# Prompt attention: six small units first, then large query tiles alternate with small ones

## The chip, the core and the metric

The kernel runs on one core of a Trainium2 chip. The metric is the device time of one execution in microseconds (us), the median of several runs. The profile comes from one further execution; its times count from the start of its span.

## The reference: what is computed

One layer of a hybrid decoder for a prompt of 512 tokens and 8 samples of 4 tokens that share all weights. After a modulated norm and one input projection, three groups of heads read the same input: A (sparse attention with three branches), B (pooling) and C (attention over keys chosen by an indexer). Their outputs are gated, projected and added to the input. The change touches only group A for the prompt: eight query heads of 128 columns, two key heads. For each query head and each block of queries:

```python
s_c = einsum('btkgd,bnkd->btkgn', qg, kc) * scale + bias     # compressed keys
p_c = masked_softmax(s_c, rel_c >= 0);  o_c = einsum(..., p_c, vc)
s_s = einsum('bktgd,bktnsd->bktgns', qt, k_s) * scale + bias # selected blocks
s_w = einsum('btkgd,bskd->btkgs', qg, kw) * scale + bias     # sliding window
o = g[:, :, 0] * o_c + g[:, :, 1] * o_s + g[:, :, 2] * o_w   # gates per head
```

Queries are normalised by an RMS norm. A query sees only keys that are not later than itself, so a query tile i of 128 (i = 0 to 3) works on 128 x (i + 1) keys.

## The kernel before, in words

The program runs in stages: compressed keys of the samples and the modulation, the input projection with its weights in a split of two parts, the prompt attention (the stage of this change), the sample attention, the output projection. Engines talk through semaphores; each has its own in-order queue, written out by hand.

**Units.** The prompt attention is a list `units` (L659). A unit is one head and one query tile: 32 A units in the order of the tile, all eight heads of tile 0 first, then tile 1, 2, 3; then 16 C units. A unit of tile i has i + 1 key tiles; this text calls tiles 0 and 1 small, 2 and 3 large, and says "one-tile" to "four-tile" unit. The queries are not normalised when they are written: the keys' bias is multiplied by the query's deviation instead, and the exponential's scale carries the inverse.

**What one unit does, engine by engine**, with u its place in the list:

- POOL, `unit_bias(u)` (L1295 to L1311): multiplies the bias of the head by the query deviation into one of two buffers `ub`. It waits for the scores of unit u - 2 (`q_s`). The bias comes from `biasE`, loaded before the stage for heads 0 to 2 of tile 0, or from `bias`, loaded in four pieces at the start of the stage.
- PE, `qk(u)` (L1767 to L1779): three products of the queries with the compressed, selected and window keys, into banks 6, 0 and 1. It waits for the scores of unit u - 1, which free those banks.
- DVE, `scores(u)` (L2573): adds the bias and takes the row maximum, three passes (L2405) and a small one (L2588, which raises `q_s`). It waits for `ub` and `qk`.
- ACT, `exps(u)` (L2316, L2324): three exponentials with row sums.
- DVE, `norm(u)` (L2827): reciprocals, gates, and a scaling of the three parts (L2839).
- PE, `turn_p(u)` (L1781, L1793 to L1796): transposes of the probabilities into banks 3, 4 and 5. It waits until the copies of unit u - 1 have emptied those banks.
- ACT, `take_slc(u)` (L2327, L2332) and DVE, `take_win(u)` (L2842, L2850, L2851): copies of the transposed probabilities to `PTP`.
- PE, `pv(u)` (L1799, L1812 to L1816): products with the values. DVE, `gated(u)` (L2853, L2859): the product with the SiLU gate in `mix`.

**The order on each queue** is a loop over steps n, in which the engines work on different units:

```python
PE:  qk(n); turn_p(n - 2); pv(n - 3)
DVE: scores(n); norm(n - 1); take_win(n - 2); gated(n - 3)
ACT: exps(n); take_slc(n - 2)
POOL: unit_bias(u), in the order of the list
```

**Loads at the start.** When the projection ends, SP issues on one queue (L1096 to L1104): the first piece of `bias`, the gate tiles of A (`mix`), then the second, third and fourth piece, then the other gates. Piece i serves the key offsets that query tile i adds, so a unit of tile i needs pieces 0 to i. `at_sem` holds the semaphore of each piece (`at_in`, `w1q_in2`, `w1q_in3`, `wa_in0`). After unit 24 POOL waits for its output DMAs and drains (L1320 to L1326), so that SP may reuse buffers. SP's loads for the sample stage wait until the products of the last A unit have been issued (`q_ps`, L1129).

Of the kernel before, what the change touches and what calls it, by code (L numbers as in the profile page):

```python
# [42 lines left out]
QT = T // P  # L43
# [8 lines left out]
AH, KVH, G = 8, 2, 4  # L52
CH = 4
# [139 lines left out]
def build(nc, I, O):  # L193
# [3 lines left out]
    with ExitStack() as ctx:  # L197
# [17 lines left out]
        def region(start):  # L215

            pos = [start]

            def place(name, rows, words, dt=F32):
                t = sb(name, rows, words, dt, at=pos[0])  # L220
                pos[0] += 4 * (-(-words // 8) * 8)
                assert pos[0] <= 229344, (name, pos[0])
                return t
            return place, pos
# [106 lines left out]
        pq, _ = region(iq_at)  # L331
# [12 lines left out]
        smp, _ = region(base_free)  # L344
# [8 lines left out]
        keep, _ = region(free_at + 12 * 1024)  # L353
# [34 lines left out]
        second, _ = region(big0 + 4 * KD * TT)  # L388
# [42 lines left out]
        ou, _ = region(base_free)  # L431
# [131 lines left out]
        at_sem, at_need = (at_in, w1q_in[2], w1q_in[3], wa_in[0]), (16, 48, 48, 32 * (3 * D // 512) + 16)  # L563
# [3 lines left out]
        def v3(tensor, pattern, /, **k):  # L567
            return tensor[:, :].rearrange(pattern, **k)
# [87 lines left out]
        bins = [j for j in range(njobs) if jobs[j][0] == "bsil"]  # L656
        last_bsil = bins[-1]
        norms_ahead = sum(j < bins[0] for j in normT)
        units = [("A", i, h) for i in range(QT) for h in range(AH)] + [("C", i, h) for i in range(QT) for h in range(CH)]  # L659
        NUA = QT * AH  # L660


# [172 lines left out]
        for p in range(3, NPOS):  # L835
            if p in ada_slots:
                n = ada_slots.index(p)
# [338 lines left out]
        def _(pool):  # L1176
# [67 lines left out]
            for j, (kind, b, t, c) in enumerate(jobs):  # L1244
# [5 lines left out]
                if kind in SIL_AT:  # L1250
                    n, blk = silj.index(j), SIL_AT[kind] + b
# [13 lines left out]
                if j in staged:  # L1265
                    n = staged.index(j)
# [13 lines left out]
                else:  # L1280
                    pool.wait_ge(m_free, j + 1)
                    v = 0 if kind == "vslc" else 1
                    src = vnat3[:, t, v * CW:(v + 1) * CW] if t < QT else vN[:, v * CW:(v + 1) * CW]
# [8 lines left out]
            b3 = v3(bias, "p (h j) -> p h j", h=12)  # L1292
            bE = v3(biasE, "p (h j) -> p h j", h=3)

            def unit_bias(u):  # L1295

                grp, i, h = units[u]
                nk, off, n = P * (i + 1), 384 - P * i, h if grp == "A" else AH + h
                if u == 0:
                    pool.wait_ge(late_in, 96)  # L1300
                if u == 3:
                    pool.wait_ge(at_sem[0], at_need[0])
                elif grp == "A" and h == 0 and i > 0:
                    pool.wait_ge(at_sem[i], at_need[i])
                if grp == "A" and i == 0:
                    pool.wait_ge(m_free, idx_of[("aq", h, 0)] + 1)
                if u >= 2:
                    pool.wait_ge(q_s, u - 1)
                src = bE[:, h, :] if u < 3 else b3[:, n, off:off + nk]
                std = q_std[:, 4 * n + i:4 * n + i + 1]  # L1310
                nc.gpsimd.tensor_scalar(ub[u % 2][:, 0:nk], src, std, None, ALU.mult).then_inc(q_b, 1)  # L1311

            pool.wait_ge(m_done, njobs)
            for u in range(len(units)):
                unit_bias(u)
                if u == 8:
                    pool.wait_ge(pl_c, 2)
                    out(O["b_pool_p"][0, 0], prw[1:16, 0:512])
                elif 9 <= u < 9 + DB:
                    b = u - 9  # L1320
                    out(O["b_pool_s"][0, b, 11:15, :], prw[DT * b:DT * b + DT, 512:1024])
                elif u == 24:
                    for i in range(4):
                        pool.wait_ge(st_out[i], 16 * len(range(i, len(staged), 4)))
                    pool.wait_ge(d_out, 16 * outs)
                    pool.drain().then_inc(ph_pool, 1)  # L1326
# [1069 lines left out]
        def _(v):  # L2396
# [276 lines left out]
            for j, (kind, b, t, c) in enumerate(jobs):  # L2673
# [27 lines left out]
                if j in ix_slot:  # L2701
                    s = ix_slot[j]
                    i = s[1]
                    nk = P * (i + 1)
                    if s[0] == "dots":
                        _, i, h, n = s
# [25 lines left out]
                if j in staged_set:  # L2732
                    n = staged.index(j)
                    if n >= 4:
                        v.wait_ge(st_out[n % 4], 16 * (n // 4))
                        i = staged[n - 4]
# [24 lines left out]
                elif kind in ("vslc", "vwin"):  # L2761
                    x = 0 if kind == "vslc" else CW
                    V.tensor_copy(vnat3[:, t, x:x + CW] if t < QT else vN[:, x:x + CW], bk[0:w, 0:CW]).then_inc(m_free, 1)
                else:
# [4 lines left out]
                    elif kind in ("cq", "aq"):  # L2769
                        n = normT.index(j)  # L2770
# [29 lines left out]
                    else:  # L2800
                        n = silj.index(j)
# [51 lines left out]
            def gated(u):  # L2853
                grp, i, h = units[u]
                v.wait_ge(q_o, u + 1)
                if (i, h) == (0, 0):
                    v.wait_ge(mx_in if grp == "A" else mxc_in, 16)
                m = mix3[:, h if grp == "A" else 12 + h, P * i:P * (i + 1)]
                V.tensor_tensor(m, bank[(7, 2)[u % 2]][:, 0:P], m, ALU.mult).then_inc(q_m, 1)  # L2859

            NU = len(units)
            for n in range(NU + 3):
                if 1 <= n < NU:
                    scores(n)
                if 0 <= n - 1 < NU:
                    norm(n - 1)
                if 0 <= n - 2 < NU:
                    take_win(n - 2)
                if 0 <= n - 3 < NU:
                    gated(n - 3)  # L2870
# [131 lines left out]
```

## Time and profile before

| what | us |
|---|---|
| median of 3 runs | 1864.53 (1857.13 to 1872.62) |
| the profiled execution | 1857.9 |
| its span, first to last instruction | 1856.2 |
| PE busy | 1701.7 (92% of the span) |
| DVE busy | 1054.5 (57%) |
| ACT busy | 670.9 (36%) |
| POOL busy | 258.4 (14%) |

The prompt attention takes the stretch from about 1213 to 1396 us of the span; its A units lie between 1213 and 1347. The busy share of a whole span is an average over stages with different limits, so this stage has to be read by itself. PEclk is the clock that TensorE was granted, 1.00 being 2.4 GHz and 0.50 being 1.2 GHz. A wait in brackets at a row's end is idle time of that engine ahead of the row, and what ended it.

### The profile page before, as it was taken

The numbers are of one execution on the slowest core, as the hardware profiler recorded it, in microseconds if no ns is written. First come the engines' busy times: TensorE is split into PE (matmuls) and PEld (weight loads), VectorE is DVE, ScalarE is ACT, GpSimd is POOL, SyncE is SP. The second block draws the span as 40 slices with busy tenths as digits, with TensorE's granted clock in tenths as the row PEclk, the third lists the DMA queues.
The fourth block names the chain that finished last, engine by engine and source line by source line (L and its number), as shares of the span: only waits on it lengthen the run. The fifth ranks groups of instructions, "written<-read, shape, count | busy, mean of one in ns | idle before, by whom it ended". The sixth has DMA issues, their size and how long they took to land.

```text
span 1856.2 us, 35417 instructions
## 1 busy us (share of the span) xinstructions
PE 1701.7 (92%) x13621; PEld 1494.8 (81%) x13621; DVE 1054.5 (57%) x2136; ACT 670.9 (36%) x1351; POOL 258.4 (14%) x427
## 2 busy tenths in 40 slices
PE   5899989999899989999999999999987777589997
PEld 3788878889898878898999999977754444389996
DVE  4666586556443566444476899869883533152331
ACT  3455565555713222233213221245444433240110
POOL 1000000000001001333000000023330155600000
PEclk9999999999899999999999999969999888789998
DMA  9987886996522322466562333280046697834330
GB/s 229 268 220 222 225 216 180 292 270 193 148 74 68 107 63 88 127 191 209 155 194 69 86 81 95 76 278 3 11 127 193 177 340 226 225 115 139 121 112 26
DMA packets 284019, 289.47 MB, mean 156 GB/s; under 512 B 33478, under 2 KB 246327, under 8 KB 282302
## 3 DMA queue, kind: packets, MB, share of 16 engines
q1 hardware_dynamic: 243553, 214.15, 41.0%
q0 software_dynamic: 18320, 56.77, 9.2%
q10 hardware_dynamic: 21978, 16.30, 3.3%
q8 instruction: 108, 1.77, 0.4%
q14 instruction: 60, 0.48, 0.1%
HBM read 271.87 MB, written 28.08 MB: 162 GB/s over the span
## 4 chain that ended last, share of the span: by engine, by line
PE 74%; DMA 5%; DVE 5%; issue 5%; ACT 3%; SPq 3%; ACTq 1%; POOLq 1%; POOL 1%; DVEq 0%
PE bank L1704 6%; PE bank L1706 6%; PE bank L1705 6%; PE bank L1454 4%; PE bank L1453 4%; PE bank L1455 4%; PE bank L2002 4%; PE bank L2004 4%; PE bank L2003 3%; PE bank L1748 3%; PE bank L1749 3%; PE bank L1750 3%; PE bank L1431 3%; PE bank L1404 2%; DMA kn<-in_cache_a_kv_dram 1%
## 5 line engine op out<-in xcount | busy, mean ns | idle before, releaser
L1704 PE MATMUL bank<-h_lo,hw_hi 128*128 128x272 f32 x1024 | 304.8, 298 | 1.7 <-DVE hw_lo L2671 0.9
L1706 PE MATMUL bank<-h_hi,hw_hi 128*128 128x272 f32 x1024 | 296.2, 289 | 0.0
L1705 PE MATMUL bank<-h_hi,hw_lo 128*128 128x272 f32 x1024 | 294.6, 288 | 0.0
L1453 PE MATMUL bank<-w1hi,xl 128*128 128x256 f32 x768 | 225.8, 294 | 6.1 <-DVE hraw L2502 3.7
L1454 PE MATMUL bank<-w1lo,xh 128*128 128x256 f32 x768 | 217.9, 284 | 0.0
L1455 PE MATMUL bank<-w1hi,xh 128*128 128x256 f32 x768 | 217.6, 283 | 0.0
L1704 PEld LDWEIGHTS bank<-h_lo,hw_hi 128*128 128x128 f32 x1024 | 192.8, 188 | 13.8 <-issue 12.2
L1705 PEld LDWEIGHTS bank<-h_hi,hw_lo 128*128 128x128 f32 x1024 | 193.3, 189 | 1.1 <-issue 1.0
L1706 PEld LDWEIGHTS bank<-h_hi,hw_hi 128*128 128x128 f32 x1024 | 192.6, 188 | 0.0
L2454 DVE TENSOR_TENSOR xd<-bank,xd 128x256 f32<-128x256 f32 (+1 forms) x256 | 90.2, 413 | 143.9 <-ACT xd L2076 143.3
L2671 DVE TENSOR_TENSOR hw_lo<-hw_raw,hw_hi 128x1024 fp32r<-128x1024 f32 x64 | 78.1, 1222 | 139.3 <-ACT hw_hi L2215 131.8
L2002 PE MATMUL bank<-mix_lo,wo_hi 128*128 128x272 f32 x512 | 150.4, 294 | 5.8 <-DVE mix_lo L2941 5.8
L1453 PEld LDWEIGHTS bank<-w1hi,xl 128*128 128x128 f32 x768 | 147.5, 192 | 8.3 <-issue 6.7
L2004 PE MATMUL bank<-mix_hi,wo_hi 128*128 128x272 f32 x512 | 149.0, 291 | 0.0
L2003 PE MATMUL bank<-mix_hi,wo_lo 128*128 128x272 f32 x512 | 148.2, 289 | 0.0
L1454 PEld LDWEIGHTS bank<-w1lo,xh 128*128 128x128 f32 x768 | 147.7, 192 | 0.4
L1455 PEld LDWEIGHTS bank<-w1hi,xh 128*128 128x128 f32 x768 | 147.5, 192 | 0.0
L1748 PE MATMUL bank<-pw_hi,h_lo 128*128 128x256 f32 x448 | 131.0, 292 | 0.0
L1749 PE MATMUL bank<-pw_lo,h_hi 128*128 128x256 f32 x448 | 128.1, 286 | 0.0
L1750 PE MATMUL bank<-pw_hi,h_hi 128*128 128x256 f32 x448 | 127.2, 284 | 0.0
L2459 DVE TENSOR_TENSOR xl<-xd,xh 128x512 fp32r<-128x512 f32 (+1 forms) x192 | 120.8, 684 | 2.2
L2081 ACT CAST xh<-xd 128x512 fp32r<-128x512 f32 (+1 forms) x192 | 113.3, 618 | 16.8 <-DVE xd L2454 14.2
(434 smaller groups left out, 3530.4 us busy)
## 6 DMA issues: line engine op xcount, KB each, us to landing
wa<-in_w_ada_dram SPq DMA_DIRECT2D x48, 1024.0 KB, 7.8
hw_raw<-in_w_in_dram SPq DMA_DIRECT2D x64, 512.0 KB, 4.0
xnat<-in_cache_a_kv_dram SPq DMA_DIRECT2D x248, 128.0 KB, 6.8
pw_raw<-in_w_in_dram SPq DMA_DIRECT2D x16, 1024.0 KB, 7.1
wo<-in_w_out_dram SPq DMA_DIRECT2D x8, 2048.0 KB, 11.6
vr<-in_cache_a_kv_dram POOLq DMA_DIRECT2D x96, 128.0 KB, 5.7
w1c<-in_a_cmp_w_dram SPq DMA_DIRECT2D x16, 512.0 KB, 6.5
kn<-in_cache_a_kv_dram SPq DMA_DIRECT2D x64, 128.0 KB, 3.0
```

Of the source, the lines that this page charges most:

```text
L1453: mm(o, lo, wh, start=at, stop=False, skip_group_check=True)
L1454: mm(o, hi, wl, start=False, stop=False, skip_group_check=True)
L1455: last = mm(o, hi, wh, start=False, stop=end, skip_group_check=True)
L1704: mm(o, wh, hl[:, k, tc], start=(k == 0), stop=False)
L1705: mm(o, wl, hh[:, k, tc], start=False, stop=False)
L1706: last = mm(o, wh, hh[:, k, tc], start=False, stop=(k == KD - 1))
L1748: mm(o, hl[:, k, tc], wh, start=(k == 0), stop=False)
L1749: mm(o, hh[:, k, tc], wl, start=False, stop=False)
L1750: last = mm(o, hh[:, k, tc], wh, start=False, stop=(k == KD - 1))
L2002: mm(o, wh[:, k, :], ml[:, k, cols], start=(k == 0), stop=False)
L2003: mm(o, wl[:, k, :], mh[:, k, cols], start=False, stop=False)
L2004: last = mm(o, wh[:, k, :], mh[:, k, cols], start=False, stop=(k == KD - 1))
```

## The change

The list of units is built in another order, and what hung on the old order is written anew. The first six units are heads 0 and 1 of tile 0, head 0 of tile 1, heads 2 and 3 of tile 0, head 1 of tile 1. Then large and small units alternate: the large ones are tile 3 (all heads), then tile 2; the small ones are the four heads left of tile 0, then the six left of tile 1. After ten pairs the small ones are used up, and six units of tile 2 follow alone. The C units come last, as before. POOL waits for the pieces of `bias` at the unit that first needs them: pieces 0 and 1 at unit 2, pieces 2 and 3 at unit 6. `biasE` serves units 0 and 1 only.

```diff
-        units = [("A", i, h) for i in range(QT) for h in range(AH)] + [("C", i, h) for i in range(QT) for h in range(CH)]
+        small = [("A", i, h) for i in (0, 1) for h in range(AH)]
+        large = [("A", i, h) for i in (3, 2) for h in range(AH)]
+        units = small[0:2] + [("A", 1, 0)] + small[2:4] + [("A", 1, 1)]
+        small = [u for u in small if u not in units]
+        while large:
+            units += large[0:1] + small[0:1]
+            large, small = large[1:], small[1:]
+        units += [("C", i, h) for i in range(QT) for h in range(CH)]
+        tiles_ready = [max(i for _, i, _ in units[0:n + 1]) + 1 for n in range(len(units))]
...
-                if u == 3:
-                    pool.wait_ge(at_sem[0], at_need[0])
-                elif grp == "A" and h == 0 and i > 0:
-                    pool.wait_ge(at_sem[i], at_need[i])
-                if grp == "A" and i == 0:
+                for x in range(0 if u == 2 else tiles_ready[u - 1] if u > 2 else QT, tiles_ready[u]):
+                    pool.wait_ge(at_sem[x], at_need[x])
+                if grp == "A":
                     pool.wait_ge(m_free, idx_of[("aq", h, 0)] + 1)
...
-                src = bE[:, h, :] if u < 3 else b3[:, n, off:off + nk]
+                src = bE[:, h, :] if u < 2 else b3[:, n, off:off + nk]
...
-                if (i, h) == (0, 0):
+                if u == 0 or u == NUA:
                     v.wait_ge(mx_in if grp == "A" else mxc_in, 16)
```

POOL at the start of the stage, before: `ub` are the two buffers of scaled bias, and 128x128 to 128x512 is a unit of one to four tiles.

```order
251 L1311 TENSOR_SCALAR ub_244<-biasE,q_std 128x128 [waits m_free,late_in,m_done]
252 L1311 TENSOR_SCALAR ub_245<-biasE,q_std 128x128 [waits m_free]
253 L1311 TENSOR_SCALAR ub_244<-biasE,q_std 128x128 [waits q_s,m_free]
254 L1311 TENSOR_SCALAR ub_245<-bias,q_std 128x128 [waits q_s,m_free,at_in]
255 L1311 TENSOR_SCALAR ub_244<-bias,q_std 128x128 [waits q_s,m_free]
256 L1311 TENSOR_SCALAR ub_245<-bias,q_std 128x128 [waits q_s,m_free]
257 L1311 TENSOR_SCALAR ub_244<-bias,q_std 128x128 [waits q_s,m_free]
258 L1311 TENSOR_SCALAR ub_245<-bias,q_std 128x128 [waits q_s,m_free]
259 L1311 TENSOR_SCALAR ub_244<-bias,q_std 128x256 [waits q_s,w1q_in2]
```

The same place on POOL now:

```order
251 L1317 TENSOR_SCALAR ub_244<-biasE,q_std 128x128 [waits m_free,late_in,m_done]
252 L1317 TENSOR_SCALAR ub_245<-biasE,q_std 128x128 [waits m_free]
253 L1317 TENSOR_SCALAR ub_244<-bias,q_std 128x256 [waits m_free,q_s,w1q_in2,at_in]
254 L1317 TENSOR_SCALAR ub_245<-bias,q_std 128x128 [waits q_s,m_free]
255 L1317 TENSOR_SCALAR ub_244<-bias,q_std 128x128 [waits q_s,m_free]
256 L1317 TENSOR_SCALAR ub_245<-bias,q_std 128x256 [waits q_s,m_free]
257 L1317 TENSOR_SCALAR ub_244<-bias,q_std 128x512 [waits m_free,q_s,wa_in0,w1q_in3]
258 L1317 TENSOR_SCALAR ub_245<-bias,q_std 128x128 [waits q_s,m_free]
259 L1317 TENSOR_SCALAR ub_244<-bias,q_std 128x512 [waits q_s,m_free]
```

The wait for the second piece (`w1q_in2`) moved from the ninth unit to the third, and those for the third and fourth piece to the seventh.

PE inside the run of four-tile units, before: `SP` are scores and probabilities, `PTP` their transposes; the first row is a query product, the fourth begins the transposes, the eighth the value products.

```order
8319 L1775 MATMUL bank<-kcP,aqT 128x31 [waits q_s]
8320 L1776 MATMUL bank<-kslcT,aqT 128x512
8321 L1777 MATMUL bank<-kwinT,aqT 128x512
8322 L1793 MATMUL bank<-con,SP_150 128x128 [waits q_td,q_ta,q_p]
8323 L1793 MATMUL bank<-con,SP_150 128x128 x3
8324 L1794 MATMUL bank<-con,SP_150 31x128
8325 L1796 MATMUL bank<-con,SP_150 128x128 x4
8326 L1812 MATMUL bank<-PTP_153,vcP 128x128 [waits q_m,q_td,q_ta]
8327 L1814 MATMUL bank<-PTP_153,vnat 128x128 x4
8328 L1816 MATMUL bank<-PTP_153,vnat 128x128 x4
```

PE now, a step with the query product of a one-tile unit:

```order
8142 L1781 MATMUL bank<-kcP,aqT 128x7 [waits q_s]
8143 L1782 MATMUL bank<-kslcT,aqT 128x128
8144 L1783 MATMUL bank<-kwinT,aqT 128x128
8145 L1799 MATMUL bank<-con,SP_150 128x128 [waits q_td,q_ta,q_p]
8146 L1800 MATMUL bank<-con,SP_150 7x128
8147 L1802 MATMUL bank<-con,SP_150 128x128
8148 L1818 MATMUL bank<-PTP_153,vcP 128x128 [waits q_m,q_td,q_ta]
8149 L1820 MATMUL bank<-PTP_153,vnat 128x128 x4
8150 L1822 MATMUL bank<-PTP_153,vnat 128x128 x4
8151 L1781 MATMUL bank<-kcP,aqT 128x31 [waits q_s]
```

In this step the query product and the transposes are small and the value products large; in the next it is the other way round. The semaphores that each of them waits for are the same.

ACT now, around two large units (128x31 marks the exponentials of a four-tile unit, `PTP` the copies that `turn_p` of the next unit waits for):

```order
812 L2330 ACTIVATE SP_152,as__155<-SP_152,as__155,q_inv 128x31 [waits q_s]
813 L2330 ACTIVATE SP_152,as__155<-SP_152,as__155,q_inv 128x512 x2
814 L2338 COPY PTP_153<-bank 128x512 [waits q_o,q_t]
815 L2330 ACTIVATE SP_150,as__155<-SP_150,as__155,q_inv 128x7 [waits q_s]
816 L2330 ACTIVATE SP_150,as__155<-SP_150,as__155,q_inv 128x128 x2
817 L2338 COPY PTP_154<-bank 128x128 [waits q_o,q_t]
818 L2330 ACTIVATE SP_151,as__155<-SP_151,as__155,q_inv 128x31 [waits q_s]
```

The copy of one large unit stands behind the exponentials of the next large one, with the small unit's between the two copies.

## Rows read from the trace of the kernel before

**Rows 1.** Windows: length; busy PE, PEld, DVE, ACT, POOL; PEclk; DMA share; GB/s.
```profile
1221.00:1241.00 20.00, 19.98 (x80) 16.29 (x79) 14.43 (x91) 9.46 (x42) 5.29 (x8) 0.50 1.08 366
1252.20:1265.70 13.50, 12.92 (x82) 10.07 (x83) 12.68 (x65) 7.72 (x29) 5.70 (x9) 1.00 0.08 24
1265.70:1298.50 32.80, 31.80 (x195) 23.75 (x195) 30.63 (x129) 17.04 (x57) 10.44 (x9) 1.00 0.01 2
1313.00:1339.60 26.60, 25.68 (x155) 18.74 (x154) 24.16 (x84) 12.81 (x36) 9.61 (x7) 1.00 0.00 1
1370.00:1390.00 20.00, 15.46 (x76) 9.17 (x76) 18.42 (x60) 8.92 (x22) 8.74 (x6) 1.00 0.00 1
1355.00:1370.00 15.00, 12.41 (x56) 8.71 (x55) 11.66 (x51) 5.05 (x18) 6.17 (x6) 0.77 0.59 183
```

**Rows 2.** Timeline, four-tile units: start, us, engine, line, operation, shape, idle before.
```profile
1327.93 0.29 PEld L1812 LDWEIGHTS bank<-PTP,vcP 31*128 31x128 f32 x2 [0.17 <-issue]
...
1328.89 0.41 ACT L2324 ACTIVATE SP<-SP,as__155,q_inv 128x31 f32<-128x31 f32 x1 [2.75 <-DVE as__155 L2588]
...
1330.13 0.30 PEld L1775 LDWEIGHTS bank<-kcP,aqT 128*128 128x128 f32 x2
...
1330.89 0.56 ACT L2332 COPY PTP<-bank 128x512 f32<-128x512 f32 x1
...
1332.48 0.20 DVE L2405 CUSTOM_DVE_ANT_0 SP<-bank,ub 128x31 f32<-128x31 f32 x1 [0.43 <-issue]
...
1333.25 0.29 PEld L1812 LDWEIGHTS bank<-PTP,vcP 31*128 31x128 f32 x2 [0.17 <-issue]
...
1334.21 0.41 ACT L2324 ACTIVATE SP<-SP,as__155,q_inv 128x31 f32<-128x31 f32 x1 [2.75 <-DVE as__155 L2588]
```

**Rows 3.** Timeline, the first step with a C unit behind the four-tile units.
```profile
1346.86 0.57 ACT L2332 COPY PTP<-bank 128x512 f32<-128x512 f32 x1
...
1347.52 0.63 PE L1793 MATMUL bank<-con,SP 128*128 128x128 f32 x4 [0.94 <-ACT PTP L2332]
```

**Rows 4.** Timeline, third scores and a two-tile bias product.
```profile
1220.42 0.16 DVE L2405 CUSTOM_DVE_ANT_0 SP<-bank,ub 128x7 f32<-128x7 f32 x1
...
1239.54 0.92 POOL L1311 TENSOR_SCALAR ub<-bias,q_std 128x256 f32<-128x256 f32 x1 [2.26 <-DVE as__155 L2588]
```

**Rows 5.** Tile bias, second piece: issue and landing; all four; the mix load.
```profile
L1098 SPq DMA_DIRECT2D bias<-bias_repeated x1: 568/568/568, 1214.6 to 1214.6; - x1
...
DMA to landing us min/median/max: 11.6/11.6/11.6
...
DMA to landing us min/median/max: 4.9/11.5/13.7
...
mix<-mixed SPq DMA_DIRECT2D x1, 2176.0 KB, 9.8
```

**Rows 6.** Tile bias, fourth piece: issue and landing.
```profile
L1098 SPq DMA_DIRECT2D bias<-bias_repeated x1: 4060/4060/4060, 1221.0 to 1221.0; - x1
...
DMA to landing us min/median/max: 11.3/11.3/11.3
```

**Rows 7.** Timeline of PE, one step of one-tile units.
```profile
1225.54 0.43 PE L1775 MATMUL bank<-kcP,aqT 128*128 128x7 f32 x2
...
1226.82 0.42 PE L1793 MATMUL bank<-con,SP 128*128 128x128 f32 x1
...
1227.60 0.79 PE L1812 MATMUL bank<-PTP,vcP 7*128 7x128 f32 x2
...
1229.33 0.43 PE L1775 MATMUL bank<-kcP,aqT 128*128 128x7 f32 x2
```

**Rows 8.** Timeline, a three-tile bias product and POOL's drain after unit 24.
```profile
1294.02 1.24 POOL L1311 TENSOR_SCALAR ub<-bias,q_std 128x384 f32<-128x384 f32 x1 [2.98 <-DVE as__155 L2588]
...
1310.35 3.10 POOL L1311 TENSOR_SCALAR ub<-bias,q_std 128x512 f32<-128x512 f32 x2 [10.06 <-issue]
...
1311.94 0.20 DVE L2405 CUSTOM_DVE_ANT_0 SP<-bank,ub 128x31 f32<-128x31 f32 x1 [1.72 <-POOL ub L1311]
```

## The prediction

> **What bounds the kernel now.** The change touches one stage, the prompt attention of head group A, so I read that stage first by stretches [rows 1], then one step of it instruction by instruction [rows 2, 3], then its start [rows 4 to 7].
>
> The reader is to see in [rows 1] that no engine has much to spare. In the stretch of four-tile units (26.60 us, five units, 5.32 us each) PE is busy 25.68 us and DVE 24.16; with three tiles (32.80 us, eight units, 4.10 each) 31.80 and 30.63; with two (13.50 us, four units, 3.38 each) 12.92 and 12.68. The one-tile units run at a granted clock of 0.50, which is 1.2 GHz, with PE busy 19.98 of 20.00 us; one takes 1229.33 - 1225.54 = 3.79 us [rows 7].
>
> So mixing large and small units can gain only what the small ones lose today. The engines' own work in a pair bounds it from below. DVE's busy time per unit is 24.16/5 = 4.83 (four tiles), 30.63/8 = 3.83 (three), 12.68/4 = 3.17 (two), and 14.43/20 of 3.79 = 2.73 (one).
>
> The second bound is a chain that passes from engine to engine. I read it in the four-tile stretch [rows 2]. Every step n queues on PE qk(n), turn_p(n-2), pv(n-3); on ACT exps(n), take_slc(n-2); and turn_p of a unit waits for take_slc of the unit before it, because both use bank 3. On ACT that copy stands behind the exponentials of the next but one unit. In equal steps this is just hidden: PE goes from one pv to the next in 1333.25 - 1327.93 = 5.32 us without a wait worth naming. Where a small unit follows large ones it already shows once: at the first C unit PE idles 0.94 us for ACT's PTP copy [rows 3].
>
> **The change part by part.** No instruction is added or removed: 32 A units and 16 C units issue what they issued, in another order. On the path that ends the stage I find six terms.
>
> *(a) The wait at the start.* Unit 2 is now a two-tile unit and takes the second bias piece. POOL waits for it there, and all later bias products queue behind. Its DMA is issued at 1214.6 and lands 11.6 us later, at 1226.2 [rows 5]. A two-tile bias product takes 0.92 us [rows 4], and DVE starts as it ends (1310.35 + half of 3.10, then 1311.94) [rows 8], so scores(2) begins at 1227.2 instead of 1220.42 [rows 4]. DVE's queue is in order, so nothing behind it moves, and PE soon runs dry. Cost 6.8 us. The four pieces landed 4.9 to 13.7 us after issue, so the term may be up to 6.7 less and 2.1 more; the two issued next to this one give 13.7 and 11.3 [rows 5, 6], so I keep 11.6. Unit 6, the first large one, also waits for the fourth piece, landed at 1221.0 + 11.3 = 1232.3 [rows 6]; its bias is wanted after the scores of unit 4, two small steps after 1227.2 and so near 1235: that wait costs nothing.
>
> *(b) The first six units.* They do on PE what the same units did before, at 1.2 GHz in both orders. After the wait the pipeline must refill: at least 0, at most a whole small step of 3.79. I take 1, since only one score pass and one query product stand with PE idle.
>
> Here a rule speaks for a cheaper start. In the row, PE was busy 19.98 of 20 us and its clock stayed at 0.50 [rows 1]; it rose only after the two-tile units had begun. The Trainium skill (TensorE: Matmul & The Clock Gate, section "What's actually happening") says that being busy releases the throttle. By that the six units would soon run at 2.4 GHz and the start would cost some 6 us less; by the row the clock rises only with the large units. The trace does not agree with the rule taken plainly, and I follow the trace; the rule's result is a rival below.
>
> *(c) Eight pairs of a four-tile unit with a small one.* Consecutive large units are tied by one chain, large query product to large query product: qk to scores 1332.48 - 1330.13 = 2.35; scores to exponentials 1334.21 - 1332.48 = 1.73; exponentials to copy 1330.89 - 1328.89 = 2.00; the copy 0.56 [rows 2]; to PE 0.09 (1346.86 + 0.57 to 1347.52) [rows 3]; the small unit's transposes; and pv of the earlier large unit 1330.13 - 1327.93 = 2.20 [rows 2]. The small transposes took 1227.60 - 1226.82 = 0.78 at 1.2 GHz [rows 7]. At 2.4 GHz half of it, 0.39, is the floor; part is a fixed gap, so I take 0.5 for one tile and 0.7 for two. The sums are 9.4 and 9.6 us per pair. Four pairs of each kind: 76.0 us. Before, the same units took 8 x 5.32 + 4 x 3.79 + 4 x 3.38 = 71.2. Cost 4.8. The floor is DVE's own work, 7.56 and 8.00 a pair, 62.2 in all: a gain of 9.0. The ceiling is PE at 1.2 GHz: the three PE parts, 2.35 + 0.5 + 2.20, once more, 14.4 a pair. I take the chain because its every link is an in-order queue or a semaphore that the order shows, and because [rows 3] show its last link waiting.
>
> *(d) Two pairs of three tiles with two.* No row gives that chain whole. DVE's work, 7.0, is the floor and the four-tile pair, 9.6, the ceiling. I take the middle, 8.3: 16.6 us against 2 x 4.10 + 2 x 3.38 = 15.0. Cost 1.6, between -1.0 and 4.2.
>
> *(e) POOL's drain after unit 24.* It idles POOL 10.06 us [rows 8]. Before, DVE waited 1.72 us for the next bias, but PE had work queued. Now unit 24 is three tiles wide and unit 25 two: bias 25 is ready about 1.24 + 10.06 + 0.92 = 12.2 us after the scores of unit 22 [rows 4, 8] and wanted three steps, one and a half pairs less those scores, 10.9 us after them. Cost 1.3, between 0 and 3.
>
> *(f) The end.* Six three-tile units stand alone at 4.10 as before. The last two units, whose transposes and products reach into the first C steps, are smaller than before, by up to 5.32 - 4.10 = 1.22 each; I take -1.2 for both, between -2.4 and 0.
>
> The sum is 6.8 + 1 + 4.8 + 1.6 + 1.3 - 1.2 = 14.3 us. What follows shifts by as much: the key loads that SP holds back until the last A unit land in the C stage, whose last 20 us have a DMA share of 0.00 [rows 1], so they don't come late. The profiled execution took 1857.9 us (span 1856.2), so 1872.2; it lies 6.6 below the median of the runs shown, 1864.5. On that median I predict **1879**.
>
> **The rivals.** *The pairs mesh (not slower).* If a copy or transpose fits earlier than the queues say, pairs cost DVE's own work: -9.0 for (c), -1.0 for (d), the rest as above: 6.8 + 1 - 9.0 - 1.0 + 1.3 - 1.2 = -2.1, or 1862. For it: PE and DVE need only 7.3 to 8 us a pair. Against it: the 0.94 us in [rows 3]. It decides once a four-tile pair costs under 8.0.
>
> *The clock falls in the alternation (slower).* A pair of 9.4 us holds some 7.3 us of PE work, 78%, in bursts. The C stretch at 1355 to 1370 had PE 83% busy with a granted clock of 0.77; that at 1370 to 1390 had 77% and 1.00 [rows 1]. So the rows leave it open. A pair at 1.2 GHz costs 5 us more; one such pair carries the loss over 1%, half of the ten give 14.3 + 25, 1904, a quarter 1891. The Trainium skill (TensorE: Matmul & The Clock Gate, section "HAM oscillation — how this bites in real kernels") says that bursts of products with gaps between them make the clock fall again and again; the first C stretch agrees, the second does not.
>
> *The start is cheap.* The clock rises among the small units, or the second piece lands early, so that (a) and (b) cost about 1 together: 1872. For it: one piece landed after 4.9 us. Against it: the second has 2,176 KB of mix issued just ahead of it on the same queue [rows 5]. The first rule above leads to the same time.
>
> **How the numbers follow.** Forecast 0.55, mesh 0.10, clock 0.20, cheap start 0.15. A measurement of this kernel tells about 1% (18.6 us) from no change. Slower by more than that: nine tenths of the clock rival, 0.18, and a quarter of the forecast, whose own range 1869 to 1890 crosses 1883: 0.14; together 0.32. Faster by over 1% would need the floors of all terms and the cheap start: 0.03. Within 1%: 0.65. The range runs from the mesh, 1862, to a clock that is low in a quarter of the pairs and some spread of the runs, 1893; what lies beyond is most of the worse clock cases.
>
> **What would show it.** Right: in the profile after, POOL's third bias product starts at the landing of the second piece, near 1226, with DVE idle about 7 us; four-tile scores then start 9.4 to 9.6 us apart; in each pair PE idles over a microsecond for ACT's copy of the large unit, and DVE about two before the large scores; the PE row of [rows 3], the first step with a C unit, moves from 1347.5 to near 1362. Wrong: pairs under 8 us, no idle time at unit 2, or a granted clock under 0.9 between the first large unit and the C units. The prediction is wrong as a whole if the stage ends no later than before.

## The result, and the profile after

The changed kernel takes 1882.88 us (median of seven runs, 1876.99 to 1895.64), the kernel before 1858.37 (seven runs, the three shown ahead among them). The ratio is 1.0124, 95% interval 1.0091 to 1.0157: slower by 1.2%. The profiled execution took 1878.5, its span 1876.5 against 1856.2.

In both profiles the first scores of the stage start at 1215.05, so the stage can be compared directly. The row of [rows 3], the first transposes beside a C unit, from PE's timeline of the changed kernel:

```profile
1372.34 0.52 PE L1799 MATMUL bank<-con,SP 128*128 128x128 f32 x3 [1.02 <-ACT PTP L2338]
```

It stood at 1347.52 and has moved by 24.8 us; the prediction said 14.3. Behind it 4.5 us came back: the span is only 20.3 longer. Part of that is the clock in the C units, low for 6.8 us before and for 3.4 now; the rest I did not follow.

The start, from the timeline of POOL, DVE and PE, to be read against [rows 4]:

```profile
1226.90 1.51 POOL L1317 TENSOR_SCALAR ub<-bias,q_std 128x256 f32<-128x256 f32 x2 [12.23 <-DMA bias<-bias_repeated]
1227.86 0.17 DVE L2411 CUSTOM_DVE_ANT_0 SP<-bank,ub 128x15 f32<-128x15 f32 x1 [7.35 <-POOL ub L1317]
1229.05 0.59 PE L1781 MATMUL bank<-kcP,aqT 128*128 128x7 f32 x2 [7.41 <-DVE as__155 L2594]
```

One wait passes through three queues: POOL waits for the second bias piece, DVE 7.35 us for POOL's product, PE 7.41 for DVE's scores.

The windows of the changed kernel, with the columns of [rows 1]. They cut the stage at large scores: four pairs with one-tile units, four with two-tile units, two pairs of three tiles with two, then three-tile units alone.

```profile
1246.73:1291.21 44.48, 37.61 (x182) 28.21 (x181) 28.67 (x128) 16.48 (x56) 13.45 (x16) 0.81 0.17 49
1291.21:1329.51 38.30, 33.28 (x208) 25.55 (x207) 31.14 (x129) 17.90 (x56) 10.44 (x9) 1.00 0.00 1
1329.51:1347.23 17.72, 15.64 (x101) 12.17 (x100) 14.26 (x65) 8.47 (x28) 4.64 (x4) 1.00 0.01 1
1347.23:1368.52 21.29, 20.89 (x128) 15.75 (x129) 19.48 (x81) 11.15 (x35) 5.59 (x5) 1.00 0.01 1
```

The pairs with one-tile units take 44.48 / 4 = 11.1 us at a mean clock of 0.81, those with two-tile units, which hold more work, 9.58 at 1.00. Cut finer, two of the one-tile pairs:

```profile
1262.88:1266.29 3.41, 3.41 (x13) 2.62 (x12) 1.04 (x4) 0.39 (x3) 0.07 (x1) 0.50 0.01 2
1266.29:1273.12 6.83, 5.11 (x31) 3.66 (x30) 5.30 (x26) 2.98 (x10) 2.38 (x3) 1.00 0.01 4
1273.12:1276.53 3.41, 3.41 (x19) 3.41 (x18) 1.62 (x7) 1.19 (x6) 0.88 (x2) 0.50 0.01 2
1276.53:1283.36 6.83, 5.11 (x29) 3.52 (x28) 4.82 (x23) 2.58 (x7) 2.13 (x2) 1.00 0.01 1
1283.36:1290.18 6.82, 6.82 (x25) 5.44 (x24) 2.70 (x12) 1.59 (x7) 1.41 (x2) 0.50 0.02 4
```

The clock alternates with the work: PE idles 1.72 us in each of the two stretches at 1.00, and a stretch at 0.50, in which PE is never idle, follows. With 1252.64 to 1256.05 these are the only low stretches between the first large unit and the C units: 17 us in all. At half speed they give away up to 8.5.

PE's idle time in those pairs, from the timeline, ahead of the first with DVE's and ACT's copies of the large unit:

```profile
1270.91 0.81 DVE L2857 COPY PTP<-bank 128x512 f32<-128x512 f32 x1
1271.31 0.57 ACT L2338 COPY PTP<-bank 128x512 f32<-128x512 f32 x1
1271.98 0.30 PE L1799 MATMUL bank<-con,SP 128*128 128x128 f32 x1 [1.72 <-ACT PTP L2338]
...
1283.00 0.30 PE L1799 MATMUL bank<-con,SP 128*128 128x128 f32 x1 [1.72 <-ACT PTP L2338]
```

The transposes of the small unit wait for ACT's copy of the large one, as [rows 3] showed once before. DVE's copy of the same unit ends at 1271.72, only 0.16 ahead of ACT's.

Last, POOL's first product behind its drain (timeline), which answers to [rows 8], and what DVE waited for it between 1245 and 1345 us (waits: total, times, longest):

```profile
1342.46 2.15 POOL L1317 TENSOR_SCALAR ub<-bias,q_std 128x256 f32<-128x256 f32 x2 [10.11 <-issue]
```

```profile
DVE SP L2411 <- POOL ub L1317: 1.4, 1, 1.4
```

The drain is as long as before, 10.1 us, and DVE waits 1.4 behind it where it waited 1.72.

### The profile page after: what moved, and what is told of

Its sections match the earlier page's. It is cut to its first block, busy times and chain, and to the rows that moved or that the text cites. A ratio compares the mean times of both kernels' runs of the same rounds, so it can differ in the third digit from the quotient of the medians.

```text
span 1876.5 us, 35440 instructions
## 1 busy us (share of the span) xinstructions
PE 1707.3 (91%) x13621; PEld 1499.1 (80%) x13621; DVE 1056.0 (56%) x2136; ACT 673.4 (36%) x1351; POOL 258.8 (14%) x427
## 4 chain that ended last, share of the span: by engine, by line
PE 73%; DVE 6%; issue 5%; DMA 5%; ACT 4%; SPq 4%; ACTq 1%; POOL 1%; POOLq 0%; DVEq 0%
PE bank L1710 6%; PE bank L1712 6%; PE bank L1711 6%; PE bank L1459 4%; PE bank L1460 4%; PE bank L1461 4%; PE bank L2008 4%; PE bank L2010 4%; PE bank L2009 3%; PE bank L1754 3%; PE bank L1437 3%; PE bank L1755 3%; PE bank L1756 3%; PE bank L1410 2%; DMA kn<-in_cache_a_kv_dram 1%
```

## The experiments

My theory was: the loss is the wait at the start (7.4), the clock that falls in the one-tile pairs (7), and the chain through the pairs with the rest (8). The rivals: the clock alone; the wait alone; a chain that does not run over ACT's copy. Times vary by half a per cent from run to run, and part of it arises ahead of this stage: the first scores started between 1210.8 and 1223.2 us in the profiles. So I give beside each ratio the length of the stage in the profile, from the first scores to those of the last A unit.

| run | median us | ratio to the kernel before, 95% | stage, us |
|---|---|---|---|
| kernel before | 1858.4 to 1862.3 | | 128.07 |
| changed kernel | 1882.88 | 1.0124 [1.0091, 1.0157] | 153.47 |
| e1_one_tile_first | 1874.13 | 1.0065 [1.0037, 1.0093] | 146.21 |
| e2_copy_ahead | 1876.1 | 1.0075 [1.0044, 1.0106] | 150.13 |
| e3_two_tile_pairs | 1867.16 | 1.0033 [1.0008, 1.0058] | 136.43 |
| e4_one_tile_late | 1884.56 | 1.0140 [1.0101, 1.0179] | 141.72 |
| e5_fill | 1874.44 | 1.0061 [1.0034, 1.0087] | 146.44 |
| e8_scale_ahead | 1864.89 | 1.0006 [0.9989, 1.0024] | 135.64 |
| e9_both_ahead | 1858.46 | 0.9976 [0.9953, 0.9998] | 127.95 |
| e10_both_ahead_after | 1865.52 | 1.0018 [0.9994, 1.0041] | 129.20 |
| e6_before_copy_ahead | 1860.7 | 0.9993 [0.9969, 1.0017] | 129.68 |
| e11_first_and_both | 1853.67 | 0.9972 [0.9949, 0.9995] | 125.86 |
| e12_drain_last | 1852.69 | 0.9963 [0.9934, 0.9992] | 122.51 |

**e1_one_tile_first: the wait at the start.**

```diff
-        units = small[0:2] + [("A", 1, 0)] + small[2:4] + [("A", 1, 1)]
+        units = small[0:4] + [("A", 1, 0), ("A", 1, 1)]
...
-                for x in range(0 if u == 2 else tiles_ready[u - 1] if u > 2 else QT, tiles_ready[u]):
+                for x in range(0 if u == 3 else tiles_ready[u - 1] if u > 3 else QT, tiles_ready[u]):
...
-                src = bE[:, h, :] if u < 2 else b3[:, n, off:off + nk]
+                src = bE[:, h, :] if u < 3 else b3[:, n, off:off + nk]
```

> The changed kernel with the same first six units in another order: the four one-tile units first, then the two two-tile ones, so that the second bias piece is wanted two small steps later; the pairs behind them are unchanged. My theory of the changed kernel's 24 us over the kernel before (1882.9 against 1858.4): about 7.4 for that wait, about 7 for the clock that falls to 0.50 in the four pairs with a one-tile unit, and about 8 for the chain through the pairs and the rest. By it this kernel takes about 1875: the DVE wait for the second bias piece goes from 7.4 us to under 1, and the pairs stay near 11. Rival one, the clock alone makes the loss and the wait only lets work pile up that is caught up later: 1881 to 1883. Rival two, the wait keeps PE idle and so keeps the clock low for longer, and the loss is larger than the wait: 1870 or less.

Measured: 1874.13, and the stage 7.26 us shorter. Its third scores, on DVE's timeline, then POOL's first two-tile product and the scores that use it:

```profile
1221.18 0.16 DVE L2411 CUSTOM_DVE_ANT_0 SP<-bank,ub 128x7 f32<-128x7 f32 x1
...
1227.14 1.83 POOL L1317 TENSOR_SCALAR ub<-bias,q_std 128x256 f32<-128x256 f32 x2 [7.15 <-DMA bias<-bias_repeated]
1228.77 0.18 DVE L2411 CUSTOM_DVE_ANT_0 SP<-bank,ub 128x15 f32<-128x15 f32 x1 [1.94 <-PE bank L1783]
```

POOL waits for the same piece until nearly the same moment (1227.14, 1226.90 before), but DVE still has one-tile scores to do, and its two-tile scores are released by PE and no longer by POOL. The wait is gone and the time is 8.8 us lower: rival one (1881 to 1883) falls, and the time of rival two (1870 or less) did not come either. That the stage is shorter by just the length of the wait is in part chance. By windows, the start up to the first large scores, of the changed kernel and then of this run, and this run's four one-tile pairs:

```profile
1215.05:1246.73 31.68, 22.39 (x83) 16.77 (x82) 15.21 (x88) 11.71 (x44) 5.26 (x6) 0.57 1.06 340
1215.80:1237.09 21.29, 18.51 (x77) 13.67 (x77) 14.14 (x89) 11.56 (x44) 5.21 (x6) 0.68 1.10 360
1237.09:1283.07 45.98, 39.22 (x188) 30.33 (x187) 28.91 (x129) 16.52 (x56) 13.44 (x16) 0.78 0.38 114
```

The start is 10.4 us shorter, and its first low stretch lasts 13.65 us instead of 27.31; what lies behind it is 3.1 us longer, with the clock low more often (the one-tile pairs take 11.5, and the first two-tile pair, with one fall in it, 11.0). So some 7 us for the wait fit the run, but are not separated from the clock. Whether the wait also keeps the clock low for longer, as rival two has it, stays open: e4 and e10 below have the same wait and were low for 17.06 us.

**e2_copy_ahead: ACT's copy ahead of the exponentials.**

```diff
             for n in range(len(units) + 2):
-                if n < len(units):
-                    exps(n)
                 if 0 <= n - 2 < len(units):
                     take_slc(n - 2)
+                if n < len(units):
+                    exps(n)
```

> The changed kernel with one exchange on ACT: in each step the copy of the transposed probabilities of unit n - 2 comes before the exponentials of unit n, not behind them. My theory says that the pair's chain runs over that copy: PE idles 1.72 us in each of these pairs for it. Without it the next wait in line, for DVE's scaling of the small unit, is about 0.8 us earlier with one-tile units and 0.4 with two-tile units (an estimate from the after rows), so the pairs shorten from 11.1 to about 10.3 and from 9.6 to 9.2, and the time falls by 4 to 6 to about 1877. If the shorter idle time also keeps the clock up, the four first pairs come to about 8.6 and the time to 1870. Rival, PE's idle time for the copy is only the place where another limit shows (DVE's queue or the clock): the wait moves to DVE with the same length and the time stays within 2 us of 1883.

Measured: 1876.1, an interval that overlaps the changed kernel's. The two-tile pairs, which should have gained 0.4 each, take 38.18 for four against 38.30. The one-tile pairs take 42.20 against 44.48, with fewer low stretches. Waits on PE for the copies between 1245 and 1345 us (columns: total, times, longest), first of the changed kernel:

```profile
PE bank L1799 <- ACT PTP L2338: 7.7, 6, 1.7
...
PE bank L1799 <- DVE PTP L2857: 5.0, 4, 1.5
```

and of this run:

```profile
PE bank L1799 <- DVE PTP L2857: 12.0, 10, 1.6
```

Every wait for ACT has become one for DVE's copy of the same transposes, of nearly the same length: 7.7 + 5.0 = 12.7 against 12.0. On the mechanism the rival is right, and the chain is not ACT's alone. Its time, within 2 us of 1883, did not come: 1876.1 is close to the theory's 1877, but not by the theory's way. In the profile the stage is 3.3 us shorter, 2.3 of it in the one-tile pairs, where the clock was low for 13.6 us instead of 17.

**e3_two_tile_pairs: no one-tile unit in a pair.** The three lines of e1, but with

```diff
-        units = small[0:2] + [("A", 1, 0)] + small[2:4] + [("A", 1, 1)]
+        units = small[0:8]
```

> All eight one-tile units first, then eight pairs of a four-tile with a two-tile unit, then the eight three-tile units alone: no wait for the second piece at unit 2, and no pair with a one-tile unit. My theory: the clock stays at 1.00 through the pairs, each takes 9.4 to 9.8 us, and the time is 6 to 9 us over the kernel before, 1865 to 1867. Rival, the clock falls in any alternation of large and small: one stretch of 3.4 us at 0.50 in each pair, 1.7 us lost each, pairs of 11.3 and 1878 to 1881. Second rival, the pairs mesh once the clock is full: pairs under 8.5 and 1857 or less.

Measured: 1867.16, 5 us over the kernel before of that batch (1861.83); the clock stays at 1.00 through all eight pairs, which take 7.73, six times 9.84, and 9.23. Both rivals fall. Its steady state shows what holds a pair. Four pairs by windows, then one by the timeline: large scores; scaling of the small unit; ACT's and DVE's copies of the large unit; transposes of the small one; large query product; next large scores.

```profile
1275.75:1315.10 39.35, 34.59 (x218) 26.50 (x217) 31.80 (x128) 17.92 (x56) 10.95 (x9) 1.00 0.00 1
```

```profile
1275.75 0.20 DVE L2411 CUSTOM_DVE_ANT_0 SP<-bank,ub 128x31 f32<-128x31 f32 x1 [1.58 <-issue]
...
1278.36 1.10 DVE L2845 TENSOR_SCALAR SP<-SP,as__155 128x15 f32<-128x15 f32 x3
...
1279.49 0.56 ACT L2338 COPY PTP<-bank 128x512 f32<-128x512 f32 x1
1279.57 0.67 DVE L2857 COPY PTP<-bank 128x512 f32<-128x512 f32 x1
...
1280.38 0.41 PE L1799 MATMUL bank<-con,SP 128*128 128x128 f32 x2 [1.19 <-DVE PTP L2857]
...
1283.35 0.31 PE L1781 MATMUL bank<-kcP,aqT 128*128 128x31 f32 x2
...
1285.59 0.20 DVE L2411 CUSTOM_DVE_ANT_0 SP<-bank,ub 128x31 f32<-128x31 f32 x1 [1.60 <-issue]
```

Two chains leave the large scores and meet again at PE. ACT's copy ends at 1280.05, behind the large unit's exponentials; DVE's at 1280.24, behind the scaling of the small unit. PE, idle for 1.19, starts as the later one is done. Whoever moves one of them finds the other 0.2 us further on.

**e4_one_tile_late: does a one-tile partner bring the clock down?**

```diff
-        small = [u for u in small if u not in units]
+        small = [u for u in small[8:] + small[:8] if u not in units]
```

> The changed kernel with the small units of the pairs in reverse order of size: the six two-tile units are paired first (with four-tile units), the four one-tile units last (two with four-tile, two with three-tile units). My theory, the clock falls where the partner is a one-tile unit: the first six pairs take 9.4 to 9.8 at a clock of 1.00, the last four have stretches at 0.50 and take about 11 and about 9.5 to 10; the time is within 3 us of 1883. Rival, the clock falls because these pairs come early, behind a start at 1.2 GHz: the first four pairs again have stretches at 0.50 and take about 11 us, and the four with one-tile units take 9.4 and 8.4.

Measured: 1884.56 (four runs of 1884.33 to 1888.89, two of 1870.67 and 1874.69), with a profiled execution of 1874.7. In that profile neither expectation holds: the six two-tile pairs ran at 1.00, as mine said, but the two late pairs of a four-tile with a one-tile unit did too:

```profile
1304.93:1323.73 18.80, 15.81 (x108) 12.72 (x107) 14.60 (x65) 8.42 (x28) 4.14 (x4) 1.00 0.01 1
```

PE idled 1.61 and 1.38 us there, in two pairs of 9.4 on average. The only fall is one stretch from 1336.76 to 1340.17, in a pair of a three-tile with a one-tile unit. So a one-tile partner, or a gap of 1.4 us, does not bring the clock down every time. Since the profile was not typical of the times, the same kernel was profiled once more:

> A second look at the run with the one-tile units late: its first profile (1874.7) lay 10 us under the median of its runs (1884.6), with the clock at 1.00 in its two late pairs of a four-tile and a one-tile unit and one low stretch in the two behind. If the missing 10 us are falls of the clock in the pairs, a profile near the median shows more stretches at 0.50 there, about 1.7 us lost for each 3.4 us of them, and pairs of 9.84 become 11 or more. If they are a later rise of the clock at the start, the pairs stay as they were and the low stretch from about 1224 is longer than its 17 us.

Measured: 1863.98 in one execution, with the same stage to 0.1 us (141.68), the same low stretch of 17 us at the start and the same single fall. The two executions differ by 10 us and their first scores by 1220.87 - 1210.80 = 10.07: that difference lies ahead of the stage. Neither is like the median, so the question is not answered; where the runs of 1884 to 1889 lost their time stays open.

**e5_fill: work in PE's gaps.**

```diff
+            def fill(n, count):
+                pe.wait_ge(q_m, n - 4)
+                for _ in range(count):
+                    mm(bank[(7, 2)[(n - 3) % 2]][:, 0:P], aqT3[:, 0, 0:P], kslcT[:, 0:P], start=True, stop=True)
...
                 if 1 <= n < len(units):
                     qk(n)
+                if 8 <= n < 16:
+                    fill(n, 4)
                 if 0 <= n - 2 < len(units):
                     turn_p(n - 2)
```

> The changed kernel with four query products (128x128) of no use written into a free bank ahead of the transposes, in the eight steps that hold the pairs with one-tile units: PE idles up to 1.72 us there, and the four take about 0.9 us at full clock. Nothing that is used changes. If the clock fell because PE had too little to do in these pairs, it now stays at 1.00 through them, they take 9.4 to 9.8 instead of 11.1, and the time falls by 5 to 7, to about 1877. If the pairs are long because of the waits alone, they stay at 11 or grow by what the idle time does not hide, and the time is 1883 or more.

Measured: 1874.44, the stage 7.03 shorter. The last three one-tile pairs and one two-tile pair, by windows, then the end of one pair's wait on the timeline:

```profile
1259.75:1297.71 37.96, 37.87 (x262) 31.19 (x262) 29.12 (x129) 16.86 (x56) 13.09 (x15) 1.00 0.01 3
```

```profile
1273.09 0.56 ACT L2345 COPY PTP<-bank 128x512 f32<-128x512 f32 x1
...
1273.75 0.30 PE L1799 MATMUL bank<-con,SP 128*128 128x128 f32 x1
```

PE is busy throughout, the clock stays at 1.00 (one low stretch remains, in the first pair), and the three pairs take 9.60, 9.39 and 9.39 where they took 11.0 to 12.6: the 9.4 of the prediction's chain, to 0.2. The small unit's transposes still start 0.10 behind ACT's copy, so the chain still sets the length; the added products fill the gap. Thirty-two needless products made the kernel faster. This sizes the clock's part: 44.48 against 38.15 for the four pairs, 6.3 us.

**e8, e9, e10: the two copies.** e8_scale_ahead is e3_two_tile_pairs with

```diff
+                scale_first = 1 <= n < NU and units[n][1] >= 2 > units[n - 1][1] and units[n][0] == "A"
+                if scale_first:
+                    norm(n - 1)
                 if 1 <= n < NU:
                     scores(n)
-                if 0 <= n - 1 < NU:
+                if 0 <= n - 1 < NU and not scale_first:
                     norm(n - 1)
```

> The order of the units of the run with two-tile pairs, and one exchange on DVE: in a step with a large unit behind a small one, the scaling of the small unit comes ahead of the scores of the large one, in the 1.6 us in which DVE waits for the query product. Theory: the pair is held by two copies of the large unit that end together, ACT's (1280.05 in that run) and DVE's (1280.24). This moves DVE's earlier by about 1.5 and the large scores later by about 0.5, and with them the exponentials and ACT's copy: so alone it brings nothing, pairs of 9.8 to 10.4, 0 to 5 us over that run. Rival, DVE's copy alone holds the pair: 8.7 to 9.0, 6 to 9 us under that run.

Measured: 1864.89; pairs of 9.60, where the theory said 9.8 to 10.4 and the rival 8.7 to 9.0. The timeline of one pair, from the large scores to the small unit's transposes:

```profile
1282.40 0.20 DVE L2411 CUSTOM_DVE_ANT_0 SP<-bank,ub 128x31 f32<-128x31 f32 x1 [0.47 <-issue]
...
1284.21 0.67 DVE L2857 COPY PTP<-bank 128x512 f32<-128x512 f32 x1
...
1286.14 0.56 ACT L2338 COPY PTP<-bank 128x512 f32<-128x512 f32 x1
...
1286.80 0.41 PE L1799 MATMUL bank<-con,SP 128*128 128x128 f32 x2 [0.96 <-issue]
```

DVE's copy is done by 1284.88; PE starts at 1286.80, 0.10 behind the end of ACT's. ("issue" as releaser is the profile's word for nothing that it sees; the time of ACT's end says more.) The theory's mechanism stands; its price for moving the scores was too high.

e9_both_ahead adds the exchange of e2 on ACT:

> The same with ACT's exchange too (the copy ahead of the exponentials). Theory of the two parallel copies: now both are early, PE's 1.19 us of idle time per pair goes, and the pair falls from 9.84 to PE's own busy time, 34.59 / 4 = 8.65, at most to 9.0; eight pairs bring 7 to 9 us against the run with two-tile pairs, which puts it 1 to 3 us under the kernel before, at about 1859. Rival, another wait takes the place at once (the scaling of the large unit, or the clock): pairs of 9.5 or more and no gain over that run.

Measured: 1858.46, ratio 0.9976. Four pairs by windows:

```profile
1270.32:1304.15 33.83, 33.83 (x218) 26.86 (x217) 29.14 (x130) 18.89 (x56) 10.44 (x9) 1.00 0.00 1
```

Pairs of 8.46, PE busy for all of it. One exchange alone brought 0.03 (ACT's, in e2) and 0.23 us a pair (DVE's), both together 9.84 - 8.46 = 1.38. Two parallel bounds look like this.

e10_both_ahead_after has both exchanges in the changed kernel's own order:

> Both exchanges in the changed kernel's own order of units. By the theory the pairs with two-tile units come to 8.7 to 9.0, those with one-tile units lose the 1.72 us of idle time and with it perhaps the falls of the clock: 8 to 9 where the clock stays up, 10 where it does not. The wait for the second piece, 7.4, stays. Gain against the changed kernel 9 to 16 us: 1867 to 1874, still over the kernel before. Rival, as in the run before: no gain over the changed kernel, 1880 or more.

Measured: 1865.52, 17 us under the changed kernel with its start wait still in place, and a little under the range expected. Three one-tile pairs:

```profile
1255.93:1278.75 22.82, 22.65 (x143) 17.46 (x143) 20.13 (x97) 12.64 (x42) 9.97 (x12) 1.00 0.21 64
```

They take 7.6 each, and the clock does not fall in any of the eight pairs with four-tile units, though the same one-tile units stand in the same places. Of the 24.3 us by which the stage is shorter, 19.7 are the eight pairs (82.78 to 63.06); 5.0 are the start, where the clock was low for 17.06 us instead of 27.31, which no row here ties to the exchanges.

**e6, e11, e12: the control, and the causes together.** e6_before_copy_ahead is the kernel before with the exchange of e2.

> The kernel before with ACT's copy ahead of the exponentials, its order of units untouched: the control for the exchange on ACT. In that order PE is busy 84.62 of 87.40 us from the first two-tile unit to the last four-tile unit, so neither exchange has idle time to take: the time stays within 2 us of the kernel before by my theory. Rival, the exchange is good in itself and alternation has nothing to do with the gain of the last two runs: 4 us or more under the kernel before.

Measured: 1860.7 against 1860.69. The exchange is worth nothing where there is no gap to close.

e11_first_and_both is e1 with both exchanges:

> The changed kernel with the two causes taken away that the runs so far show: the one-tile units first (no wait for the second piece) and both exchanges (PE's idle time in the pairs, and with it the falls of the clock). If they add, the 7.3 us of the start come off the 1865.5 of both exchanges alone: about 1858, 4 under the kernel before; pairs of 7.6 and 8.45 as in those runs. If the late start was covered in part by the shorter pairs, 1862 or more.

Measured: 1853.67, ratio 0.9972, under the 1858 of the sum. So both gains are there together. That they add to the microsecond is not shown: against e10's profile the eight pairs are the same (63.06 in both), and the start is 3.2 us shorter (23.49 against 26.64), not 7.3, with the clock low for 20.48 us instead of 17.06. e12_drain_last also moves POOL's drain:

```diff
-                elif u == 24:
+                elif u == len(units) - 1:
```

> The same with POOL's drain behind its last bias product in place of unit 24's. In the run with both exchanges DVE still waits 3.8 us for a bias product behind the drain, and PE is busy only 4.09 of the next 6 us: without it about 2 us less than the run beside it. If the two window loads that wait for the drain are wanted early in the sample stage, no gain or a loss of up to 10.

Measured: 1852.69, ratio 0.9963. DVE's waits for POOL's products from 1210 to 1400 us, in e11 and then in e12:

```profile
DVE SP L2411 <- POOL ub L1317: 6.6, 4, 3.8
```

```profile
DVE SP L2411 <- POOL ub L1317: 3.7, 4, 1.1
```

From the first three-tile scores to the last A scores e11 takes 39.31, e12 36.35: 2.96 us less in the trace, but 1 us between the medians of runs that spread over 14.7 and 23 us does not resolve it. Both are below the kernel before, with intervals that leave out 1; e11, e12 and e9 can't be told apart.

## Why the prediction was right and wrong

The direction was right, and the time, 1879 against 1882.9, lies inside the range, but that it is so near is partly luck. The forecast was 14.3 us on top of 1864.5, the median of three runs; over seven runs that median is 1858.4, and the change cost 24.5. The sum was 10 us too small and its base 6 us too high. The likeliest class, within 1%, did not come: the measured 1.2% lies just over. Term by term, the stage's 24.8 us against the 14.3:

| term | predicted | measured | from |
|---|---|---|---|
| (a) wait at the start | 6.8 | 7.4 | DVE's and PE's rows |
| (b) rest of the start | 1 | 31.68 - 7.4 - (4 x 3.79 + 2 x 3.38) = 2.4 | windows |
| (c) eight pairs | 4.8 | 44.48 + 38.30 - 71.2 = 11.6 | windows |
| (d) two smaller pairs, (e) the drain | 2.9 | 17.72 - 15.0 = 2.7 | windows |
| (f) the end | -1.2 | 24.8 - 24.1 = 0.7 | what is left |

**(a)** held in mechanism and length, and without it (e1) the time falls by about as much, the clock's share not separated. The cheap start fell: neither did the piece land early nor did the clock rise among the small units before the pairs began; it was low until 1245.81.

**(b)** was too small in one respect: I priced the two-tile units at 3.38, their value at 1.00, but two of them now run at 0.50. Before, the first two-tile units also stood at 0.50 (the clock rose at 1248.7), so only part of this is new. It was not separated from the refilling of the pipeline.

**(c)** is the step that failed, in half of its pairs and by its clock. For two-tile pairs the chain gave 9.6, and 9.58 was measured. For one-tile pairs it gave 9.4 and 11.1 was measured; e5 shows the chain's length as 9.4 once the clock stays up. What the forecast lacked is the rival *the clock falls in the alternation*, which had 0.20. It came true in all four one-tile pairs and in none of the others, at a lower price than the rival's 5 us a pair, since only a part of each pair was at 0.50: 6.3 us for four. I had written that the rows leave it open, and then given the forecast 0.55 as one case for both kinds of pair. The one-tile pairs, with the least work for PE, deserved a chance of their own. My own sign of being wrong, a granted clock under 0.9 between the first large unit and the C units, came in part: 0.81 over the four one-tile pairs, 0.93 over the whole stretch (1246.73 to 1372.34).

The Trainium skill (TensorE: Matmul & The Clock Gate, section "HAM oscillation — how this bites in real kernels") names bursts of products with gaps between them; in its own example the gaps are waits for DMA that last longer than the bursts. Here the clock fell behind gaps of 1.72 us, with 5.11 us of PE's work in the same row. So the rows of the one-tile pairs, and the cure in e5 and e10, agree with the page in kind and not in measure; e4's two late pairs, with gaps of 1.4 and 1.6 us at a clock of 1.00, show no fall at all. What decides between them was not found.

**(c)'s last link** was named only half. I had read ACT's copy as the end of the chain, because [rows 3] show it; DVE's copy of the same unit ended 0.16 us from it in the changed kernel's rows above, 0.2 in e3's. The sum came out right because the two chains are equally long. A plan built on it, the exchange on ACT alone, brought nothing in the two-tile pairs.

**The mesh** had its place in the queues, not in the idle shares: with both exchanges the pairs do come to 7.6 and 8.46, near the 7.56 and 8.00 of DVE's own work that I had set as the floor.

**(d), (e)** Together they came out right. DVE waited 1.4 us for the product behind the drain; predicted 1.3. But this wait lies inside (d)'s second pair, which took 8.76 us where the first, without such a wait, took 8.96: that it made the stage longer is not shown. Without the drain e12 saves 3 us in the trace of a tighter order. **What follows shifts by as much** was not quite so: 4.5 of the 24.8 came back.

## What to carry to other kernels

Alternating large and small units on in-order queues shortened nothing by itself here: write down the chain from one large unit to the next over all engines, and look for a second chain that ends at the same time before moving an instruction of the first. A gap on TensorE may cost twice, once as idle time and once through the clock behind it, so the units with the least matrix work are the ones to check. When loads arrive in pieces, the first units must live on the first pieces; a queue in order turns one early want into a wait for all.

## What the runs showed of the hardware

The length of the first low stretch varied with little relation to the order of the units. The changed kernel and e4 share their first six units and the wait among them; the clock was low for 27.31 us in the one, for 17.06 in both profiles of the other. The kernel before and e6, with the same work on PE, showed 30.7 and 34.1, and e12 10.2, with a second fall of 6.8 in its first pair. Ten us more at 0.50 are up to five of time, as much as several effects here, so single profiles of such a stage should be compared pair by pair and not by their ends alone.

I had not expected that adding work would gain time: e5's needless products took no time of their own and won 6.3 us of the clock.

POOL's idle time at the drain behind unit 24, with its waits for output DMAs, was 10.1 us in all thirteen profiles that have it there, whatever the order of the units; what it consists of was not separated.
